# A layer-norm and projection stage re-ordered by token tiles, indexer logits taken in halves, and two sums waited for by eighths

## The chip, the cores and the metric

The kernel runs as one program on one core of one Trainium2 chip. The metric is the device time of one execution in microseconds. The profile is one further execution, taken by the hardware profiler. Its engines are PE (TensorE; PEld is its weight load), DVE (VectorE), ACT (ScalarE), POOL (GpSimd) and SP (SyncE, which here issues DMAs only).

## What is computed

```python
h = concat([meta (16 tokens), x (512 frames), padding]);  h = layernorm(h, ln_in_g, ln_in_b)
p = h @ w_in                     # columns: indexer, latent, RWKV operands, queries, two gates
A: score = sum_h w_h * relu(q_idx_h @ LN(k_idx));  keep the 128 best keys of each query
   attention over the kept latents RMS(c_kv), through w_uk and w_uv
B: RWKV-7 time mixing (token shift, decay, delta-rule scan), normed, plus a bonus, gated
mixed = sigmoid(g_A) * (A @ w_pa) + sigmoid(g_B) * (B @ w_pb)
h1 = layernorm(2**0.25 * h + mixed @ w_o)
out = layernorm(2**0.25 * h1 + PEER(h1))      # 8 heads, product keys, 16 of 16384 experts each
```

All of it is float32. The output holds the 512 frames; the 16 meta tokens are dropped from it. A meta token is a key for every frame, and its own queries are not needed.

## The kernel before

The stages run one after the other, with a barrier of all engines between them: `project`, `attend`, `scan_chunks`, `join`, `peer`. The order on each engine is written out by hand, and semaphores tie the engines together. Each engine works through its own list in order, so what stands behind a waiting instruction waits too.

**`project`.** The tokens lie in five tiles: 16 meta tokens, then four tiles of 128 frames. DVE takes the moments of all tiles (L315 to L321), ACT the roots (L484), DVE the reciprocals and the normalised rows (L322 to L328), each step for all five tiles before the next step. PE then turns a tile into columns (L599 to L612), DVE and ACT apply gain and shift to four of its eight blocks each (`whole`, L339 and L501; two buffers), ACT copies the result into `hT_hl` part 0 (`high_h`, rounded to the matmul's type) and DVE writes what the rounding lost into part 1 (`low_h`, semaphore `hT_low`). PE waits for all five (L613), makes the eight rows of the indexer's head weights (`wi`, L617 to L621), and then 40 column tiles of `w_in`, in pairs. A column tile is 128 output columns for all tokens. Its weights are split in the same way: ACT copies (`high`, L480), POOL subtracts (`low`, L297), two buffers. Each column tile is 16 products with the high weights (both parts of h, L632) and 8 with the low ones (L637). For column tiles 0 to 23 each product runs as two matmuls of 264 tokens (`pair`, 48 matmuls); for the gates, tiles 24 to 39, as one of the 512 frames (`gate_pair`, 24 matmuls). The order of the column tiles is: 0 to 3 the indexer's queries, 4 its key, 5 the latent, 6 to 19 the RWKV operands, 20 to 23 the queries, 24 to 39 the gates.

After column tile 5 come the sums for the indexer's key (`ki`) and the latent (`ckv`) over partitions, as products with ones (L668), between which DVE squares (L363, L367) and ACT takes roots (L549). After tiles 9, 11, 13 and 17 (`LOGITS_AFTER`) PE makes the indexer logits of one tile of 128 queries against the keys that it may see (144, 272, 400, 528), eight heads in a row, into two pairs of banks (L672 to L681). ACT applies relu into two buffers (L560), DVE adds the heads up with their weights (L387, L390) and then finds the 128 best keys in 16 rounds of `max` and `match_replace` (L396 to L400). PE's logits of head n wait for the relu of head n-2 (bank), ACT's relu n for DVE's use of relu n-2 (buffer). After the fourth tile DVE makes the token shift (L408 to L417) and the rest of the RWKV operands; ACT's squashing (L575) and PE's low-rank products (`lows`) wait for it.

**`join`.** PE multiplies the branches by `w_pa` (eight column blocks) and `w_pb` (eight). DVE multiplies each block by its gate into `gates` (L1509). When all sixteen are done, one DVE instruction adds the two halves (L1529), and PE starts on `w_o` (L1486).

**`peer`.** ACT copies the eight blocks of h1T into `h_hl` part 0 (L1843), DVE subtracts (L2056, `h_low`), then ACT makes the high weights of the first three tiles of the stream (L1850) and POOL the low ones (L1825). PE waits for all eight blocks of both parts (L1969) before its first tile (L1951, L1955). DVE multiplies the token rows by gain and shift (L2063) and ranks the product keys head by head (L2067 on).

## Time and profile before

| what | value |
|---|---|
| median of 3 timed runs | 2013.41 us (2011.8 to 2021.27) |
| the profiled execution's own time | 2007.64 us |
| its span, first to last instruction | 2005.9 us |
| granted TensorE clock, mean over the span | 0.967 of full speed |
| PE busy | 1879.4 us (94%) |
| DVE busy | 1534.1 us (76%) |
| `project` / `join` / `peer` in the span | 0 to 343 / 572 to 712 / 712 to 2006 us |

The span leaves out 1.7 us of the execution's own time. A busy share is an average over stages: which engine a stage waits for is read from that stage's rows. "Idle before" in square brackets behind a row is the time for which the engine had stood when the row began, and what released it.

### The profile page before, as it was taken

What the parts mean: (1) busy time and instruction counts of PE and PEld (TensorE: products, weight loads), DVE (VectorE), ACT (ScalarE), POOL (GpSimd) and SP (SyncE); (2) the same over time, 40 slices, a digit from 0 to 9 for tenths busy, and PEclk for the clock granted to TensorE, in tenths of its full rate; (3) what the DMA queues carried; (4) which work ended last, traced back from release to release, by engine and by line L of the source; (5) the groups of instructions that cost most, each with busy time, mean ns of one, the idle gap of its engine ahead of it and who ended that gap; (6) DMA issues with size and microseconds to landing.
All of it is one profiled execution on the core that took longest, in us unless ns stands there. A gap on an engine that the chain in (4) does not pass through costs nothing.

```text
span 2005.9 us, 34096 instructions
## 1 busy us (share of the span) xinstructions
PE 1879.4 (94%) x13250; PEld 1607.7 (80%) x13250; DVE 1534.1 (76%) x2826; ACT 763.0 (38%) x1113; POOL 606.2 (30%) x403
## 2 busy tenths in 40 slices
PE   5989999999998979999999999969999999999996
PEld 4978876568963469999999999958888878889995
DVE  6277994534554279999989999858888878879897
ACT  3222543733210043343356666523333333333332
POOL 2321334000000054555542222342223332245550
PEclk9988999989999989999999999979999999999998
DMA  3211222010050053443578889899999999989991
GB/s 129 74 54 52 89 100 94 1 43 4 4 210 0 0 184 128 139 136 128 173 262 316 319 313 324 299 402 354 362 363 371 349 359 353 372 307 344 371 355 63
DMA packets 173719, 416.53 MB, mean 208 GB/s; under 512 B 13952, under 2 KB 89216, under 8 KB 170384
## 3 DMA queue, kind: packets, MB, share of 16 engines
q1 hardware_dynamic: 119728, 256.16, 37.1%
q0 software_dynamic: 36864, 134.23, 17.7%
q10 hardware_dynamic: 16992, 24.26, 3.3%
q8 instruction: 95, 1.56, 0.3%
q14 instruction: 40, 0.33, 0.0%
HBM read 363.08 MB, written 51.51 MB: 207 GB/s over the span
## 4 chain that ended last, share of the span: by engine, by line
PE 44%; DVE 14%; DMA 4%; issue 1%; ACT 0%; SPq 0%; DVEq 0%; ACTq 0%
PE ps L2036 24%; PE ps L1951 11%; PE ps L1955 5%; PE ps L2009 3%; DMA gates<-dense_gates 2%; DVE is_place L2123 2%; DMA coef<-parked_gelu 2%; DVE is_place L2118 1%; DMA w_staged<-in_stream 1%; DVE picks L2126 1%; DVE top_at L2084 1%; DVE top_at L2093 1%; DVE s_head L2087 1%; DVE best_at L2084 1%; DVE best_at L2093 1%
## 5 line engine op out<-in xcount | busy, mean ns | idle before, releaser
L2036 PE MATMUL ps<-w_hl,coef_hl 128*128 128x512 f32 x2304 | 534.0, 392 | 16.6 <-DVE coef_hl L2210 16.6
L2036 PEld LDWEIGHTS ps<-w_hl,coef_hl 128*128 128x128 f32 x2304 | 433.1, 188 | 110.7 <-DVE coef_hl L2210 18.1
L1951 PE MATMUL ps<-h_hl,w_hl 128*128 128x384 f32 (+1 forms) x2304 | 447.3, 346 | 15.5 <-DVE h_hl L2056 8.8
L1951 PEld LDWEIGHTS ps<-h_hl,w_hl 128*128 128x128 f32 x2304 | 406.8, 190 | 29.6 <-issue 9.0
L1566 POOL DMA_INDIRECT gathered_rows<-in_u_rows,pick_index x128 | 162.8, 1272 | 375.1 <-DVE pick_hidden L1576 355.5
L1885 ACT ACTIVATE w_hl<-w_staged 128x1024 fp32r<-128x1024 f32 x143 | 152.2, 1064 | 241.7 <-PE ps L2036 153.9
L1566 POOL DMA_INDIRECT gathered_rows<-in_v,pick_index x128 | 165.8, 1295 | 234.5 <-DVE h_tok L1585 196.9
L1955 PE MATMUL ps<-h_hl,w_hl 128*128 128x384 f32 (+1 forms) x1152 | 230.0, 340 | 0.0
L1955 PEld LDWEIGHTS ps<-h_hl,w_hl 128*128 128x128 f32 x1152 | 203.5, 188 | 5.0
L1825 POOL TENSOR_TENSOR w_hl<-w_staged,w_hl 128x1024 fp32r<-128x1024 f32 x64 | 162.6, 2544 | 136.8 <-ACT w_hl L1850 111.4
L1585 DVE SCALAR_TENSOR_TENSOR h_tok<-gathered_rows,pick_hidden,h_tok 128x1024 f32<-128x1024 f32 x128 | 164.0, 1281 | 6.7 <-DVE h_tok L1585 0.5
L632 PE MATMUL ps<-hT_hl,w_hl 128*128 128x264 f32 (+1 forms) x1024 | 168.6, 323 | 0.0
L2179 DVE TENSOR_TENSOR w_hl<-w_staged,w_hl 128x1024 fp32r<-128x1024 f32 x130 | 157.8, 1219 | 12.4 <-ACT w_hl L1885 12.4
L297 POOL TENSOR_TENSOR w_hl<-w_staged,w_hl 128x1024 fp32r<-128x1024 f32 x40 | 102.9, 2572 | 212.4 <-ACT w_hl L480 212.4
L632 PEld LDWEIGHTS ps<-hT_hl,w_hl 128*128 128x128 f32 x1024 | 151.1, 199 | 14.3 <-issue 2.8
L1576 DVE CUSTOM_DVE_ANT_0 gathered_rows<-gathered_rows,h_tok 128x1024 f32<-128x1024 f32 x128 | 153.0, 1219 | 0.0
L1885 ACT ACTIVATE w_hl<-h1T 128x1024 fp32r<-128x1024 f32 x78 | 83.1, 1065 | 182.9 <-PE ps L2036 133.7
L2210 DVE TENSOR_TENSOR coef_hl<-coef,coef_hl 128x384 fp32r<-128x384 f32 x128 | 71.2, 556 | 52.2 <-ACT coef_hl L1921 52.1
L2206 DVE TENSOR_TENSOR coef<-coef,gates 128x384 f32<-128x384 f32 x128 | 70.9, 554 | 51.7 <-ACT coef L1927 19.3
L1856 ACT ACTIVATE h1T<-ps 128x384 f32<-128x384 f32 x102 | 50.0, 491 | 156.2 <-PE ps L1955 153.2
L1820 POOL IOTA count<- 128x16 f32 x1 | 0.1, 149 | 360.4 <-POOLq L111 360.4
L1900 ACT ACTIVATE lot<-ps 128x512 f32<-128x512 f32 x96 | 96.5, 1111 | 20.2 <-PE ps L2009 18.7
(315 smaller groups left out, 2517.4 us busy)
## 6 DMA issues: line engine op xcount, KB each, us to landing
w_staged<-in_stream SPq DMA_DIRECT2D x132, 512.0 KB
h1T<-in_v SPq DMA_DIRECT2D x66, 512.0 KB
w_staged<-in_v SPq DMA_DIRECT2D x62, 512.0 KB
dense_gates<-lot SPq DMA_DIRECT2D x24, 1024.0 KB
gates<-dense_gates SPq DMA_DIRECT2D x16, 1536.0 KB
w_staged<-in_w_in_t SPq DMA_DIRECT2D x40, 512.0 KB
parked_gelu<-h1T ACTq DMA_DIRECT2D x102, 192.0 KB
coef<-parked_gelu SPq DMA_DIRECT2D x102, 192.0 KB
```

What stands on the lines that cost most here:

```text
L297: nc.gpsimd.tensor_tensor(w_hl[:, j, 1, :], w_staged[:, j, :], w_hl[:, j, 0, :].bitcast(F32), ALU.subtract).then_inc(w_low, 1)
L632: nc.tensor.matmul(banks[b], w_hl[:, j, 0, P * k:P * (k + 1)], hT_hl[:, part, k, lo:hi], start=(k == 0 and part == 0), stop=False)
L1566: nc.gpsimd.indirect_dma_start(gathering["rows"][:, slot, :], None, table, bass.IndirectOffsetOnAxis(gathering["index"][:, column:column + ...
L1576: nc.vector.tensor_tensor_reduce(rows, rows, h_tok[:, 0, :], 1.0, 0.0, ALU.mult, ALU.add, gathering["hidden"][:, n:n + 1]).then_inc(gather ...
L1585: nc.vector.scalar_tensor_tensor(h_tok[:, 0, :], gathering["rows"][:, slot, :], gathering["hidden"][:, pick:pick + 1], h_tok[:, 0, :], ALU ...
L1825: nc.gpsimd.tensor_tensor(w_hl[:, j % RING, 1, :], staged[:, j % RING, :], w_hl[:, j % RING, 0, :].bitcast(F32), ALU.subtract).then_inc(w_ ...
L1885: nc.scalar.activation(w_hl[:, s % RING, 0, :], stage[place_of(s)], ACT.Copy).then_inc(w_high, 1)
L1900: nc.scalar.activation(lot[:, n % 2, :, FOUR * q:FOUR * (q + 1)].rearrange("p k n -> p n k"), ps[:, 4 + q, :].rearrange("p (n k) -> p n k" ...
L1951: nc.tensor.matmul(ps[:, bank, 0:width], w_hl[:, j % RING, 0, P * k:P * (k + 1)], h_hl[:, part, k, lo:SEQ], start=(k == 0 and part == 0), ...
L1955: last = nc.tensor.matmul(ps[:, bank, 0:width], w_hl[:, j % RING, 1, P * k:P * (k + 1)], h_hl[:, 0, k, lo:SEQ], start=False, stop=(k == KD ...
L2036: last = nc.tensor.matmul(ps[:, 2 + 2 * t + half, :], coef_hl[:, k % HLS, c, P * t:P * (t + 1)], w_hl[:, s % RING, v, 512 * half:512 * (ha ...
L2179: v_.tensor_tensor(w_hl[:, s % RING, 1, :], stage[place_of(s)], w_hl[:, s % RING, 0, :].bitcast(F32), ALU.subtract).then_inc(late_low, 1)
```

## The change

Nothing is computed differently for the frames. The order changes in `project`, `join` and at the start of `peer`.

1. **Token tiles.** DVE's and ACT's lists in the first stage go tile by tile (moments, root, normalised rows, gain and shift, high, low), with the tiles interleaved by hand. ACT takes a square root of a constant first. ACT's high weights of column tiles 0 and 1 and of `wi` stand between the tiles.
2. **Columns piece by piece.** Column tiles 0 and 1 are made for the frames alone, in two pieces: tokens 16 to 263 when three tiles' `hT_low` are there, tokens 264 to 527 when all five are. PE's turning of the last tile stands between the two first pieces. `wi` follows them. Column tiles 2 and 3 and 20 to 23 become `frames_pair` (one matmul of 512, the former `gate_pair`): the meta tokens' query columns are no longer made.
3. **Sums.** The sum of `ki` moves ahead of column tile 6, both sums of squares behind it, `ki` before `ckv`.
4. **Logits in halves.** Four heads follow the first column tile of a pair in `LOGITS_AFTER`, four the second, on PE and on ACT.
5. **Branch sums by eighths.** In `join` DVE adds the gated halves block by block (`mix`) between its gate products, and PE's first `w_o` product waits for one eighth at a time.
6. **h1 by eighths.** In `peer` PE's first tile waits for `h_low` block by block, and ACT makes the first high weights after four of its eight copies.

```diff
+            def moments(i):
+                n = TILES[i][1]
                 dve.wait_ge(x_landed[i], 16)
                 for c in range(2):
                     put(v_.bn_stats(stats[0:n, i, c, :], tok(i)[:, 512 * c:512 * (c + 1)]))
...
+                settle()
                 v_.bn_aggr(mv[0:n, i, :], stats[0:n, i, :, :]).then_inc(var_ready, 1)
...
+            moments(0)
+            moments(1)
+            normed(0)
+            moments(2)
+            normed(1)
+            normed(2)
+            dve.wait_ge(params_landed, 16)
+            whole_h(0)
+            moments(3)
+            whole_h(1)
+            low_h(0)
+            normed(3)
+            whole_h(2)
+            low_h(1)
+            moments(4)
+            low_h(2)
+            normed(4)
+            whole_h(3)
+            low_h(3)
+            whole_h(4)
+            low_h(4)
...
-            dve.wait_ge(tile_read, CT_CKV + 1 + 2)
-            v_.tensor_tensor(sq[:, 0, :], ckv, ckv, ALU.mult).then_inc(squared, 1)
-            dve.wait_ge(summed, 2)
+            dve.wait_ge(summed, 1)
             put(v_.scalar_tensor_tensor(in_halves(ki), ps[:, 2:4, 0:HALF], -1.0 / HD, in_halves(ki), ALU.mult, ALU.add))
             settle()
             v_.tensor_tensor(sq[:, 1, :], ki, ki, ALU.mult).then_inc(squared, 1)
+            dve.wait_ge(tile_read, CT_CKV + 1 + 2)
+            v_.tensor_tensor(sq[:, 0, :], ckv, ckv, ALU.mult).then_inc(squared, 1)
             dve.wait_ge(roots, 1)
...
+            dve.wait_ge(roots, 2)
+            put(v_.reciprocal(root[:, 0, :], root[:, 0, :]))
+            settle()
+            put(v_.scalar_tensor_tensor(ckv, ckv, par("kv_g"), root[:, 0, :], ALU.mult, ALU.mult))
...
+            nc.scalar.activation(std[:, NT:NT + 1], eps[:, 0:1], ACT.Sqrt)
+            def std_of(i):
+                n = TILES[i][1]
                 act.wait_ge(var_ready, i + 1)
                 nc.scalar.activation(std[0:n, i:i + 1], mv[0:n, i, 1:2], ACT.Sqrt, bias=eps[0:n, 0:1]
                                      ).then_inc(std_ready, 1)
-            high(0, 0, 1, free=False)
-            high(1, 1, 1, free=False)
-            act.wait_ge(wiw_landed, 16)
-            nc.scalar.activation(wi_hl[:, 0], wi_w[:, :, :], ACT.Copy).then_inc(wi_high, 1)
-            act.wait_ge(params_landed, 16)
...
+            std_of(0)
+            std_of(1)
+            std_of(2)
+            act.wait_ge(params_landed, 16)
+            whole_h(0)
+            high_h(0)
+            high(0, 0, 1, free=False)
+            std_of(3)
+            whole_h(1)
+            high_h(1)
+            act.wait_ge(wiw_landed, 16)
+            nc.scalar.activation(wi_hl[:, 0], wi_w[:, :, :], ACT.Copy).then_inc(wi_high, 1)
+            whole_h(2)
+            high_h(2)
+            high(1, 1, 1, free=False)
+            std_of(4)
+            whole_h(3)
+            high_h(3)
+            whole_h(4)
+            high_h(4)
...
+            def column(i, j):
+                high(i * 2 + (j + 2), j, i + 2)
+                act.wait_ge(tile_done, i * 2 + (j + 1))
+                nc.scalar.activation(in_halves(p_all[:, i * 2 + j, 1:PW]), ps[:, 4 + 2 * j:6 + 2 * j, 0:HALF], ACT.Copy
+                                     ).then_inc(tile_read, 1)
...
-            with act.Fori(0, INDEX) as i:
-                pair(i)
+            query_pair(1)
+            pair(INDEX - 1)
+            column(INDEX, 0)
...
+            column(INDEX, 1)
             for i in range(INDEX + 1, OPERANDS):
-                pair(i)
-                if i in LOGITS_AFTER:
-                    relus(LOGITS_AFTER.index(i))
-            pair(OPERANDS)
+                for j in range(2):
+                    column(i, j)
+                    if i in LOGITS_AFTER:
+                        relus(LOGITS_AFTER.index(i), range(4 * j, 4 * j + 4))
...
                 pe.wait_ge(hT_bank, 2 * i + 2)
                 pe.sem_inc(hT_read, 1)
+            def some_columns(j, lo, hi):
+                dst = ps[:, 4 + 2 * j, lo - META:hi - META]
+                pe.wait_ge(w_high, j + 1)
+                for k in range(KD):
+                    for part in range(2):
+                        nc.tensor.matmul(dst, w_hl[:, j, 0, P * k:P * (k + 1)], hT_hl[:, part, k, lo:hi],
+                                         start=(k == 0 and part == 0), stop=False)
+                pe.wait_ge(w_low, j + 1)
+                for k in range(KD):
+                    last = nc.tensor.matmul(dst, w_hl[:, j, 1, P * k:P * (k + 1)], hT_hl[:, 0, k, lo:hi],
+                                            start=False, stop=(k == KD - 1))
+                return last
+            for i in range(4):
+                turn(i)
+            pe.wait_ge(hT_low, 3)
+            some_columns(0, META, HALF)
+            turn(4)
+            some_columns(1, META, HALF)
             pe.wait_ge(hT_low, len(TILES))
+            some_columns(0, HALF, T).then_inc(tile_done, 1)
+            some_columns(1, HALF, T).then_inc(tile_done, 1)
             pe.wait_ge(wi_low, 1)
...
-            with pe.Fori(0, INDEX) as i:
-                pair(i)
+            frames_pair(1)
+            pair(INDEX - 1)
             pe.wait_ge(wi_taken, 1)
             for i in range(NT):
                 last = nc.tensor.transpose(ps[:, 0, HEADS * i:HEADS * (i + 1)], wi_by_head[:, P * i:P * (i + 1)],
                                            ident[0:HEADS, 0:HEADS])
             last.then_inc(wi_done, 1)
+            pe.wait_ge(tile_read, CT_KI + 1 + 2)
+            sums(pair_ones, ki, 2)
+            columns(INDEX, 0, [(0, HALF), (HALF, T)])
             pe.wait_ge(wi_copied, 1)
             pe.wait_ge(squared, 1)
+            sums(pair_ones, sq[:, 1, :], 2)
+            pe.wait_ge(squared, 2)
             sums(ones, sq[:, 0, :], 0)
-            sums(pair_ones, ki, 2)
-            pair(INDEX)
-            pe.wait_ge(squared, 2)
-            pe.wait_ge(roots, 1)
-            sums(pair_ones, sq[:, 1, :], 0)
+            columns(INDEX, 1, [(0, HALF), (HALF, T)])
             for i in range(INDEX + 1, OPERANDS):
-                pair(i)
-                if i in LOGITS_AFTER:
-                    pe.wait_ge(ki_ready, 1)
-                    logits(LOGITS_AFTER.index(i))
-            pair(OPERANDS)
-            pair(OPERANDS + 1)
+                for j in range(2):
+                    columns(i, j, [(0, HALF), (HALF, T)])
+                    if i in LOGITS_AFTER:
+                        pe.wait_ge(ki_ready, 1)
+                        pe.wait_ge(roots, 2)
+                        logits(LOGITS_AFTER.index(i), range(4 * j, 4 * j + 4))
+            frames_pair(OPERANDS)
+            frames_pair(OPERANDS + 1)
...
             pe.wait_ge(o_landed, 16)
-            pe.wait_ge(mixed_ready, 1)
             for i in range(NT):
...
                     for k in range(KD):
+                        if n == 0:
+                            pe.wait_ge(mixed_ready, k + 1)
                         last = nc.tensor.matmul(ps[:, n % 4, :], gates_a[:, k, P * i:P * (i + 1)],
                                                 w_o[:, k, 512 * half:512 * (half + 1)], start=(k == 0), stop=(k == KD - 1))
...
-            dve.wait_ge(branch_read, 2 * KD)
-            v_.tensor_tensor(gates_a, gates_a, gates_b, ALU.add).then_inc(mixed_ready, 1)
+            def mix(c):
+                dve.wait_ge(branch_read, KD + c + 1)
+                v_.tensor_tensor(gate(c), gate(c), gate(KD + c), ALU.add).then_inc(mixed_ready, 1)
+            for c in range(KD):
+                take_branch(KD + c)
+                if c:
+                    mix(c - 1)
+            mix(KD - 1)
...
-            for j in range(3):
+            for k in range(KD):
+                nc.scalar.activation(h_hl[:, 0, k, :], h1T[:, k, :], ACT.Copy).then_inc(h_high, 1)
+                if k == 3:
+                    high(0, 0, 1, free=False)
+            for j in range(1, 3):
                 high(j, j, 1, free=False)
...
                 for k in range(KD):
+                    if first:
+                        pe.wait_ge(h_low, k + 1)
                     for part in range(2):
...
-            pe.wait_ge(h_high, KD)
-            pe.wait_ge(h_low, KD)
```

## Rows read from the trace of the kernel before

**Rows 1.** The page: shares of the chain that ended last.

```profile
PE 44%; DVE 14%; DMA 4%; issue 1%; ACT 0%; SPq 0%; DVEq 0%; ACTq 0%
```

**Rows 2.** Windows (length, busy by engine, granted clock, DMA): last three tiles; columns 0-5; last third.

```profile
20.50:29.10 8.60, 1.07 (x9) 0.87 (x10) 8.19 (x14) 7.00 (x15) 0.83 (x1) 0.79 0.32 115
36.10:71.60 35.50, 35.50 (x291) 35.34 (x289) 2.14 (x2) 8.38 (x11) 12.01 (x5) 1.00 0.20 71
...
229.20:341.50 112.30, 108.99 (x465) 86.52 (x464) 94.67 (x49) 55.45 (x62) 44.03 (x16) 1.00 0.30 102
```

**Rows 3.** Timeline, first stage (start, duration, engine, line, operands, count, idle before).

```profile
10.20 1.28 ACT L486 ACT_TABLE_LOAD   x1 [10.20 <-DVE mv L321]
...
16.61 4.72 POOL L297 TENSOR_TENSOR w_hl<-w_staged,w_hl 128x1024 fp32r<-128x1024 f32 x2
...
20.50 1.91 DVE L335 TENSOR_TENSOR hT_hl<-attended,hT_hl 128x1024 fp32r<-128x1024 f32 x1
...
25.15 1.49 ACT L506 ACTIVATE h1T<-ps,params 128x128 f32<-128x128 f32 x4
...
27.81 1.23 DVE L335 TENSOR_TENSOR hT_hl<-h1T,hT_hl 128x1024 fp32r<-128x1024 f32 x1 [0.19 <-ACT hT_hl L499]
...
29.09 7.18 PE L619 MATMUL ps<-hT_hl,wi_hl 128*8 128x512 f32 x24 [6.33 <-DVE hT_hl L335]
```

**Rows 4.** Timeline, PE: two successive gate tiles of 512 frames.

```profile
287.38 3.87 PE L632 MATMUL ps<-hT_hl,w_hl 128*128 128x512 f32 x16
...
292.95 3.87 PE L632 MATMUL ps<-hT_hl,w_hl 128*128 128x512 f32 x16
```

**Rows 5.** Timeline, PE: from the end of column tile 5 to tile 9.

```profile
75.80 1.16 PE L668 MATMUL ps<-work,ones 128*128 128x264 f32 x4 [3.88 <-DVE work L363]
...
90.99 1.05 PE L668 MATMUL ps<-work,pair_ones 128*128 128x264 f32 x4
...
97.72 4.09 PE L632 MATMUL ps<-hT_hl,w_hl 128*128 128x264 f32 x32
```

**Rows 6.** Windows: the four stretches of logits, one for each tile of queries.

```profile
103.70:110.35 6.65, 3.68 (x18) 2.72 (x17) 3.69 (x7) 3.37 (x9) 2.35 (x1) 0.78 0.31 114
...
124.02:131.94 7.92, 5.31 (x18) 2.88 (x17) 4.27 (x7) 4.11 (x9) 2.34 (x1) 0.75 0.25 91
...
145.10:155.74 10.64, 6.96 (x17) 2.68 (x17) 8.72 (x22) 4.86 (x9) 2.35 (x1) 0.82 0.22 74
...
180.80:191.63 10.83, 9.16 (x33) 5.82 (x32) 6.01 (x7) 5.60 (x9) 2.34 (x1) 0.74 0.23 75
```

**Rows 7.** Timeline, PE and DVE: logits, the column tile behind them, ends of best-key searches.

```profile
103.70 0.52 PE L679 MATMUL ps<-arena 64*128 64x144 f32 x4
...
105.66 0.69 PE L679 MATMUL ps<-arena 64*128 64x144 f32 x4 [1.44 <-ACT decay L560]
...
110.35 5.91 PE L632 MATMUL ps<-hT_hl,w_hl 128*128 128x264 f32 x32
...
149.85 0.11 DVE L403 MEMSET h1T<- 64x64 f32 x1
...
183.09 1.75 PE L679 MATMUL ps<-arena 64*128 64x512 f32 x8 [1.01 <-ACT decay L560]
...
218.69 0.11 DVE L403 MEMSET h1T<- 64x64 f32 x1
```

**Rows 8.** Timeline, `join`: the last gate product, the sum, PE's restart.

```profile
641.57 0.69 DVE L1509 TENSOR_TENSOR arena<-ps,arena 128x512 f32<-128x512 f32 x1 [2.74 <-PE ps L1454]
642.29 4.42 DVE L1529 TENSOR_TENSOR arena<-arena 128x4096 f32<-128x4096 f32 x1
...
655.66 0.69 DVE L1542 SCALAR_TENSOR_TENSOR h_tok<-h_tok,ps 128x512 f32<-128x512 f32 x1 [8.95 <-PE ps L1486]
```

**Rows 9.** Timeline, start of `peer`: PE's first tile and DVE's first ranking.

```profile
719.01 5.28 PE L1951 MATMUL ps<-h_hl,w_hl 128*128 128x512 f32 x16 [8.75 <-DVE h_hl L2056]
...
744.16 1.65 DVE L2081 MAX8 top<-s_head 128x8 f32<-128x128 f32 x8 [0.86 <-ACT s_head L1877]
```

More of the change, by code:

```diff
@@ L336, in low_h, with whole_h @@
                                  hT_hl[:, 0, :, t0:t0 + n].bitcast(F32), ALU.subtract).then_inc(hT_low, 1)
-            for i, (t0, n) in enumerate(TILES):
+            def whole_h(i):
+                n = TILES[i][1]
                 dve.wait_ge(hT_bank, 2 * i + 1)
@@ L547, in root_of, with relus @@
             def root_of(n, bank, scale, e):
-                act.wait_ge(summed, (1, 3)[n])
+                act.wait_ge(summed, (3, 2)[n])
                 nc.scalar.activation(in_halves(root[:, n, :]), ps[:, bank:bank + 2, 0:HALF], ACT.Sqrt, bias=eps[:, e:e + 1],
                                      scale=scale).then_inc(roots, 1)
-            def relus(i):
+            def relus(i, heads):
                 w = WIDTH[i]
-                for h in range(HEADS):
+                for h in heads:
                     n = HEADS * i + h
@@ L598, in _, with turn @@
             pe.wait_ge(consts_made, 2)
-            for i, (t0, n) in enumerate(TILES):
+            def turn(i):
+                n = TILES[i][1]
                 pe.wait_ge(ln_done, i + 1)
@@ L670, in sums, with logits @@
                 last.then_inc(summed, 1)
-            def logits(i):
-                for h in range(HEADS):
+            def logits(i, heads):
+                for h in heads:
                     n = HEADS * i + h
@@ L1398, in join @@
         gate = lambda c: gates[:, c, :]
-        gates_a, gates_b = gates[:, 0:KD, :], gates[:, KD:2 * KD, :]
+        gates_a = gates[:, 0:KD, :]
         pb_landed, o_landed = sem("w_pb_landed"), sem("w_o_landed")
@@ L1525, in _ @@
             v_.tensor_tensor(y, y, out_gate[:, :, META:T], ALU.mult).then_inc(ob_ready, 1)
-            for n in range(2 + PAIRS, 2 * KD):
+            for n in range(2 + PAIRS, KD):
                 take_branch(n)
-            dve.wait_ge(branch_read, 2 * KD)
-            v_.tensor_tensor(gates_a, gates_a, gates_b, ALU.add).then_inc(mixed_ready, 1)
+            def mix(c):
[6 more added lines that the diff above has]
+            mix(KD - 1)
             def take_turned(i):
@@ L1841, in _ @@
                 act.sem_inc(act_parked[j], 16)
-            for k in range(KD):
-                nc.scalar.activation(h_hl[:, 0, k, :], h1T[:, k, :], ACT.Copy).then_inc(h_high, 1)
             def high(s, j, landings, free=True):
@@ L1941, in _, with tile @@
             pe.sem_inc(tile_done, 1)
-            def tile(s, j, bank, width, low, before):
+            def tile(s, j, bank, width, low, before, first=False):
                 pe.wait_ge(w_high, s + 1)
@@ L1976, in _ @@
                     if m < 2:
-                        tile(s, j, tile_bank(m, True), SEQ, (w_low, s + 1), [(q_copied, i * 4 + (2 * r + m + 1))])
+                        tile(s, j, tile_bank(m, True), SEQ, (w_low, s + 1), [(q_copied, i * 4 + (2 * r + m + 1))], first=j == 0)
                         continue
```

50 lines of the change are left out of this document (20 added, 30 removed).

## The prediction

> **What bounds the kernel now.** I read the chain of waits first, then windows stage by stage, then the timeline at each edited place. The chain gives PE 44% and DVE 14% [rows 1]; PE is busy 94% of the span, so time is won only where PE stands idle or runs at the half clock while something late holds it. In steady columns it does neither: columns 0 to 5 keep PE busy for all of 35.50 us at granted clock 1.00, 5.92 us a column tile [rows 2]. So I looked for stretches where it does. There are five. Until 29.04 us the first stage waits for DVE's last `low` [rows 3]. Behind column tile 5 PE waits 3.88 us for a square [rows 5]. The four stretches of logits run at clock 0.74 to 0.82 with PE busy about half to 85% [rows 6]. In `join` one addition of 4.42 us stands between the last gate product and `w_o` [rows 8]. At `peer` PE waits 8.75 us for the last `low` of h1 [rows 9]. The change touches all five; each is costed from its own rows.
>
> **Token tiles and pieces.** DVE is the bound here: in the last 8.60 us, three tiles' columns, it is busy for 8.19 [rows 2]. The change gives it the same instructions in another order, so its list can't end much before 29.04. It can save the table load of 1.28 that stands behind the first moments [rows 3]. It can lose where POOL now falls between DVE's tiles: while POOL made its lows (4.72 for two) the same DVE instruction took 1.91 instead of 1.23 [rows 3]. POOL makes three such results, so I charge 3 x 0.7 = 2.1, and the list ends at 29.04 - 1.28 + 2.1 = 29.9. Two tiles at 2.87 [rows 2] stand behind the third `hT_low`: it comes at 24.2. Column tile 0's first piece is 24 matmuls of 248 tokens: 5.92 / 48 x 248/264 = 0.116 each, 2.8 us, plus the cold start. `wi` shows the cold start's price: 7.18 [rows 3], against 5.57 for 24 matmuls as wide at full clock (the distance of two gate tiles [rows 4]), so 1.6. The piece ends at 28.6. The fifth tile's turn is queued behind it on PE, some 1.1; then whole, high and low, which took 25.15 to 29.04 in the old order, 3.9 [rows 3]: `hT_low` 5 is there at 33.6, 4.6 later than before, but PE fills that time with tile 1's first piece (29.7 to 32.5). Second pieces 2 x 2.96, `wi` 5.57: column tile 2 begins at 45.1, where before it began at 36.10 + 2 x 5.92 = 47.9. **-2.8**. Bounds: with no lock and the pieces wholly under DVE's work -8; with every lock doubled, and the pieces waiting for weights, 0.
>
> The Trainium skill (SBUF — State Buffer, section "SBUF: two separate sides") calls the port pair that VectorE and GpSimd share an exclusive lock: who starts first has it for a whole instruction and the other blocks. The trace agrees (1.91 against 1.23). If a DVE instruction waited out a whole POOL one each time, 2.36 instead of 0.7, the list would end 5 us later and this term be about +2; (b) below holds that case.
>
> **Column tiles 2 and 3** as matmuls of 512: 5.57 instead of 5.92 each, **-0.7** [rows 2, 4]. Tiles 20 to 23 save as much each, but behind them stands what waits for DVE's squashing, which doesn't come earlier for it: 0, or -1.4 if it does.
>
> **Sums.** From 71.92 (75.80 less the idle of 3.88) to 97.72, where tile 9 begins, 25.8 us went to three column tiles, the sums, the wait and a half-clocked start [rows 5]. Afterwards `ki`'s sum needs only ACT's copy of tile 4, and a column tile covers each DVE square: three tiles x 5.92, sums 1.05 + 2 x 1.05, and 0.2 of waits, 21.1. **-4.7** (-4 to -5.5: PE may lose a wait of 1 where `ki`'s square is late).
>
> **Logits in halves.** The four stretches last 6.65, 7.92, 10.64 and 10.83, together 36.0 [rows 6]. Three of the column tiles behind them start at half clock; one took 5.91 for the 32 matmuls that take 4.09 at full clock [rows 7, 5]: some 4.8 in all. Together 40.8. Of a half, PE must wait only for two relus. The first four heads of the first stretch were issued by 106.35, 2.65 after its start; those of the last by 184.84, 4.0 after [rows 7, 6]; the two between gave 3.1 and 3.5. Eight halves: 2 x (2.65 + 3.1 + 3.5 + 4.0) = 26.5. To be added: ACT's relus wait for buffers that DVE is late to read, because it is still finding the last tile's best keys (until 149.85 [rows 7] while the third stretch had begun at 145.10 [rows 6]); ACT's next `high` is queued behind that relu, and PE's column behind the `high`. I charge 4.2 for the third tile, 0.2 for the second, and one more fall of the clock, 1.6: 32.5. The gain is 8.3 on PE. DVE's search ends with the last stretch: before at 218.69, 27.1 behind the end of the fourth stretch (191.63), and that distance stays, so **-8.5** (0, if DVE's search is the chain and the halves only shift waits, to -16, if all relus hide). From there the token shift, the squashing and the gates move along: PE is busy for 108.99 of 112.30 [rows 2].
>
> **Branch sums by eighths.** PE stood from 641.57, when DVE took its last gate product, to the end of the addition at 646.71 [rows 8]. Afterwards eight additions of 0.55 (4.42 / 8) fall into DVE's gaps of 2.74 between gate products, and PE needs the last eighth only as the eighth of eight products: 5.2 gone. `w_o` doesn't start cold either. DVE's first use of it came 8.95 after the sum; gate blocks, four products each, came every 2.74 + 0.69 = 3.43, so eight products at that rate take 6.9 [rows 8]: 2.0 more. **-7.2** (-5.2, if it starts cold all the same, to -7.5).
>
> **h1 by eighths.** PE stood 8.75 for the last of eight `low` blocks [rows 9] and could start some blocks earlier. But what counts next is DVE's ranking, on the chain from there, and it stood only 0.86 for its scores [rows 9]; behind that the limit is DVE's own scaling of rows. **-0.8** (-1.4, if the scaling also comes earlier, to +1.4, if waits by block keep PE cold for longer: the cold start cost its first 16 matmuls 5.28 - 3.87 = 1.4 [rows 9, 4]).
>
> Sum: -2.8 - 0.7 - 4.7 - 8.5 - 7.2 - 0.8 = **-24.7** on 2007.64, so 1982.9. The median of the runs is 5.8 above the profiled execution: **1988.7**.
>
> **Rivals.** (a) The pieces of 248 tokens run slowly. No matmul of this split type in the rows is narrower than 264. Plain float32 sums took 1.05 for four half products, two to a product of 264, 0.5 a product [rows 5]; if 48 narrow matmuls ran at 0.42 to 0.5, each first piece would take 10 to 12 instead of 2.8. Then wi would end at 58 to 60 and the stage lose 10 to 12 instead of winning 2.8: about 2002. For it: the old cut, 264 + 264, is as narrow as the kernel goes. Against it: nothing in the rows ties rate to width.
>
> (b) The early terms don't come. DVE's searches are the chain through the logits and the locks eat the token tiles: -4.7 - 7.2 - 0.8 = -12.7, 2000.7. For it: the third stretch waited for DVE already. Against it: PE idled for its relus also in the first stretch, when DVE had nothing to search.
>
> (c) Slower. There are now eight short pauses where there were four, behind column tiles 8 to 13, 16 and 17. If PE falls to the half clock at each and stays there through the next column tile, a tile takes 48 x 0.22 = 10.6 instead of 5.9 (a partly cold one lost 5.91 - 4.09 = 1.8 [rows 7, 5]). Eight tiles x 4.7 = 38 eat the sum: +13, 2027; it decides from six cold tiles on. For it: the clock did fall in all four stretches (0.74 to 0.82 [rows 6]). Against it: a half pauses PE for about 2, and in the last third, where PE also stands 3.3 in all, the clock stayed at 1.00 [rows 2].
>
> The Trainium skill (TensorE: Matmul & The Clock Gate, section "A second HAM failure mode: psum-queue depth-cycling") speaks for (c): there short idle times between groups of matmuls make the clock swing, and throughput is lost in re-warming. No row here shows it for pauses as short as these.
>
> (d) Better: no locks, no late relus: -8 - 0.7 - 5 - 14 - 7.4 - 1 = -36, 1977.
>
> **How the numbers follow.** My forecast 0.52, (a) 0.18, (b) 0.17, (d) 0.08, (c) 0.05. The likeliest is 1989; its own range is 1981 to 1996. To leave out no more than 2 in 10 the range takes in (a) and (b) up to 2004 and most of (d): 1976 to 2004. No change within 0.5%, some 10 us, can be told from none: the bound is 2003.3. My forecast, (d), most of (b) and six tenths of (a) lie below it: 0.85; same 0.10, slower 0.05.
>
> **What would show it.** Column tile 2 beginning near 45 in the profile; narrow matmuls at 0.12 each. PE never over 1.5 idle before a sum. Each half of logits under 4.5, granted clock over 0.85 between 90 and 210, DVE's last search ending about 17 us earlier than at 218.69 (2.8 + 0.7 + 4.7 + 8.5). In `join` under 1.5 between the last gate product's end and the first `w_o` product. At `peer` the first ranking under 1 earlier, relative to the stage's start. Wrong would make it: matmuls of 248 at 0.4, DVE lows over 2 us in the first stage, or a clock near 0.5 across whole column tiles behind the halves.

## The result

The changed kernel takes 2002.63 us in the median of 11 runs (1995.43 to 2008.81), the kernel before 2013.41 (2011.14 to 2022.65). The ratio is 0.9947, its 95% interval 0.9931 to 0.9963: faster by 10.7 us. That is about the half per cent that the prediction took as its bound, and the interval reaches to both sides of it. The forecast was 1989, 24.7 below; the time lies inside the range, and the gain is under half of it. The profiled execution took 2005.58 itself, 3 above the median.

The projection stage up to the sums came nearly as drawn up. PE's timeline of the changed kernel (start, duration, line, operands, count, idle before):

```profile
29.00 2.07 PE L673 MATMUL ps<-hT_hl,w_hl 128*128 128x248 f32 x16
...
44.35 3.84 PE L707 MATMUL ps<-hT_hl,w_hl 128*128 128x512 f32 x16
...
88.05 0.52 PE L754 MATMUL ps<-arena 64*128 64x144 f32 x4
...
90.63 4.16 PE L707 MATMUL ps<-hT_hl,w_hl 128*128 128x264 f32 x32
...
99.24 5.68 PE L707 MATMUL ps<-hT_hl,w_hl 128*128 128x264 f32 x32
...
139.78 4.64 PE L754 MATMUL ps<-arena 64*128 64x400 f32 x8 [5.34 <-ACT decay L609]
144.35 5.35 PE L707 MATMUL ps<-hT_hl,w_hl 128*128 128x264 f32 x32
...
167.31 5.69 PE L707 MATMUL ps<-hT_hl,w_hl 128*128 128x264 f32 x32
...
177.15 1.75 PE L754 MATMUL ps<-arena 64*128 64x512 f32 x8 [1.01 <-ACT decay L609]
```

Matmuls of 248 tokens run at the full rate (0.13 each). Column tile 2 begins at 44.35 (47.9 before, 45.1 forecast), and column tile 8 ends at 88.05, where before it ended at 97.72 [rows 5]: -9.7, forecast -8.2. The collision that the prediction gave as a sign of being wrong did come once: of DVE's lows, 1.23 alone, one took 3.27 and one 1.93 beside POOL, and DVE's list ended at 32.8 instead of 29.9, but PE had the first pieces to do meanwhile. A half of logits costs PE 2.6 to 4.0, but for the sixth, which with its waits takes 9.9 (134.4 to 144.35); all eight together 32.4. Three column tiles behind halves start at half clock (5.68, 5.35 and 5.69 for 32 matmuls that take 4.09 [rows 5]), another 4.4. The forecast of 32.5 held 1.6 for this. The last logits end at 178.9, before at 191.7. On DVE less comes of it. Its timeline, the beginnings of second halves and the end of the last search:

```profile
98.60 3.30 DVE L411 SCALAR_TENSOR_TENSOR decay<-decay,wi_tok 128x144 f32<-128x144 f32 x4 [5.37 <-ACT decay L609]
...
177.13 4.57 DVE L411 SCALAR_TENSOR_TENSOR decay<-decay,wi_tok 128x528 f32<-128x528 f32 x4 [6.27 <-ACT decay L609]
...
207.25 0.11 DVE L424 MEMSET h1T<- 64x64 f32 x1
```

DVE waits for second halves, and its last search ends 11.4 earlier than at 218.69 [rows 7], not 17: 28.4 behind the last logits, where before it was 27.1. PE is then 16 ahead (its first low-rank product comes at 213.05 instead of 229.2), and ACT, which must wait for DVE's token shift, holds it up (ACT and PE, same columns):

```profile
210.31 0.65 ACT L627 ACTIVATE arena<-arena 64x528 f32<-64x528 f32 x1 [5.41 <-DVEq L438]
...
216.41 2.05 PE L731 MATMUL ps<-arena,lora 64*128 64x264 f32 x8 [1.33 <-ACT decay L591]
...
218.39 5.55 PE L707 MATMUL ps<-hT_hl,w_hl 128*128 128x512 f32 x16
```

The column tile behind starts at half clock (5.55 for 16 matmuls that take 3.87 [rows 4]), and the stage ends 12 earlier. In its last third the same 465 matmuls take 116.25, at a mean clock of 0.97, that took 112.30 at 1.00 [rows 2] (window, columns as there): 4.0 of the 16 are lost here.

```profile
213.00:329.25 116.25, 112.17 (x465) 88.63 (x464) 98.24 (x50) 56.70 (x64) 47.51 (x16) 0.97 0.28 98
```

In `join` the wait is gone: PE goes on from the last branch product to `w_o` while DVE still adds (PE and DVE):

```profile
636.46 13.90 PE L1564 MATMUL ps<-w_o,arena 128*128 128x512 f32 x32
636.66 0.69 DVE L1587 TENSOR_TENSOR arena<-ps,arena 128x512 f32<-128x512 f32 x1 [2.15 <-PE ps L1531]
637.27 1.28 DVE L1609 TENSOR_TENSOR arena<-arena 128x512 f32<-128x512 f32 x2
```

PE no longer stands before the first `w_o` product, and the last transposes behind `w_o` begin 12.1 earlier (697.02 instead of 709.16), in a stage that began 5.0 earlier: -7.1.

At `peer` it went wrong (DVE's lows of h1, POOL's first low of the weights, PE's first tile, the first ranking):

```profile
702.37 2.50 DVE L2142 TENSOR_TENSOR h_hl<-h1T,h_hl 128x512 fp32r<-128x512 f32 x4 [2.82 <-ACT h_hl L1944]
...
705.97 2.38 POOL L1911 TENSOR_TENSOR w_hl<-w_staged,w_hl 128x1024 fp32r<-128x1024 f32 x1 [3.01 <-ACT w_hl L1933]
706.14 4.89 PE L2040 MATMUL ps<-h_hl,w_hl 128*128 128x512 f32 x12 [7.15 <-ACT w_hl L1933]
706.44 8.60 DVE L2142 TENSOR_TENSOR h_hl<-h1T,h_hl 128x512 fp32r<-128x512 f32 x4 [1.58 <-ACT h_hl L1944]
...
715.09 1.22 PE L2040 MATMUL ps<-h_hl,w_hl 128*128 128x512 f32 x2 [2.03 <-DVE h_hl L2142]
...
738.22 1.65 DVE L2167 MAX8 top<-s_head 128x8 f32<-128x128 f32 x8 [9.71 <-ACT s_head L1964]
```

Four lows of h1 take 2.50; the next four, under POOL's lows of the weights, 8.60. From ACT's first copy of h1T to the first ranking it is now 36.5, before 31.2. So much is lost where the change put work. More is lost where it put none. The scan has the same instructions; a window of 35 us in it, at the same place of the work, first of the changed kernel, then of another profile of the kernel before (length, busy by engine and instructions, granted clock, DMA):

```profile
440.00:475.00 35.00, 33.05 (x778) 31.21 (x776) 14.15 (x36) 8.42 (x21) 0.00 (x0) 0.80 0.01 3
```

```profile
453.00:488.00 35.00, 32.92 (x977) 30.98 (x977) 16.23 (x42) 10.15 (x25) 0.00 (x0) 0.99 0.02 4
```

PE is busy for 33 in both, but at a granted clock of 0.80 it gets through 778 matmuls, at 0.99 through 977. Behind the ranking, too, this profile is slower than that of the kernel before, by 4 (1247.4 against 1243.7 in the table below). But a second profile of the changed kernel has 1241.2 there, so that can't be put down to the change.

### The profile page after: what moved, and what is told of

Its sections match the earlier page's. It is cut to its first block, busy times and chain, and to the rows that moved or that the text cites. A ratio compares the mean times of both kernels' runs of the same rounds, so it can differ in the third digit from the quotient of the medians.

```text
span 2003.7 us, 33792 instructions
## 1 busy us (share of the span) xinstructions
PE 1882.9 (94%) x13106; PEld 1605.0 (80%) x13106; DVE 1542.3 (77%) x2833; ACT 763.0 (38%) x1114; POOL 606.3 (30%) x403
## 4 chain that ended last, share of the span: by engine, by line
PE 40%; DVE 15%; DMA 7%; issue 1%; ACT 1%; SPq 0%; DVEq 0%; ACTq 0%
PE ps L2122 21%; PE ps L2040 11%; PE ps L2044 6%; DMA gates<-dense_gates 4%; PE ps L2095 3%; DVE is_place L2209 2%; DMA coef<-parked_gelu 2%; DVE is_place L2204 1%; DMA w_staged<-in_stream 1%; DVE picks L2212 1%; DVE top_at L2170 1%; DVE top_at L2179 1%; DVE s_head L2173 1%; DVE best_at L2170 1%; DVE best_at L2179 1%
## 5 line engine op out<-in xcount | busy, mean ns | idle before, releaser
L1652 POOL DMA_INDIRECT gathered_rows<-in_u_rows,pick_index x128 | 162.4, 1268 | 378.2 <-DVE pick_hidden L1662 358.5
L1671 DVE SCALAR_TENSOR_TENSOR h_tok<-gathered_rows,pick_hidden,h_tok 128x1024 f32<-128x1024 f32 x128 | 164.0, 1282 | 6.3
L707 PE MATMUL ps<-hT_hl,w_hl 128*128 128x264 f32 (+1 forms) x864 | 158.9, 342 | 0.0
L707 PEld LDWEIGHTS ps<-hT_hl,w_hl 128*128 128x128 f32 x864 | 135.9, 198 | 20.0 <-issue 3.4
```

The source lines that it names most:

```text
L707: nc.tensor.matmul(banks[b], w_hl[:, j, 0, P * k:P * (k + 1)], hT_hl[:, part, k, lo:hi], start=(k == 0 and part == 0), stop=False)
L1652: nc.gpsimd.indirect_dma_start(gathering["rows"][:, slot, :], None, table, bass.IndirectOffsetOnAxis(gathering["index"][:, column:column + ...
L1671: nc.vector.scalar_tensor_tensor(h_tok[:, 0, :], gathering["rows"][:, slot, :], gathering["hidden"][:, pick:pick + 1], h_tok[:, 0, :], ALU ...
```

## The experiments

The kernels were built from the changed kernel, if nothing else is said. Ratios are to the kernel before, run beside each, with 95% intervals; the runs were made on at least four chips, so kernels are better compared by ratio than by time. "changed" in the table is the run reported above. The stretches, one profile each, are worked out from the traces: first `w_uk` matmul, from there to the first matmul of `join`, to ACT's first copy in `peer`, to the first ranking, to the last expert product. In all twenty the scan has the same instructions, but for the transposes that four of them add.

```
kernel           ratio   95% interval     w_uk at  to join  to copy  to rank  to last
before           1                          346.8    225.5    140.7     31.2   1243.7
before_again     1.0002  0.9984 - 1.0021    348.1    227.7    142.5     32.5   1242.7
before_peer_new  1.0020  1.0007 - 1.0033    349.2    225.5    140.7     36.8   1246.6
before_late6     1.0048  1.0023 - 1.0073    348.4    232.5    144.6     32.5   1246.5
before_late12    1.0038  1.0018 - 1.0059    347.1    231.7    141.9     32.4   1249.6
changed          0.9947  0.9931 - 0.9963    334.8    232.5    134.4     36.5   1247.4
after_again      0.9930  0.9910 - 0.9951    336.7    233.5    137.1     36.6   1241.2
peer_old         0.9912  0.9885 - 0.9939    337.9    233.5    134.7     32.6   1244.1
peer_pool_late   0.9941  0.9924 - 0.9959    336.5    226.2    134.5     32.7   1249.0
join_old         0.9990  0.9974 - 1.0006    337.9    233.9    140.7     36.5   1246.9
halves_old       0.9959  0.9945 - 0.9973    339.1    234.0    134.4     36.5   1244.0
stage_only       0.9930  0.9917 - 0.9943    334.1    226.1    141.8     32.4   1241.6
halves_only      0.9941  0.9918 - 0.9965    335.6    231.9    142.0     32.4   1242.5
join_only        0.9928  0.9908 - 0.9949    338.3    233.6    134.4     32.6   1240.4
peer_only        0.9987  0.9970 - 1.0004    334.0    226.6    144.7     36.3   1242.9
late6            0.9932  0.9908 - 0.9956    338.4    230.0    134.6     32.6   1239.3
late12           0.9924  0.9900 - 0.9947    338.0    229.8    134.6     31.1   1247.4
best1            0.9941  0.9919 - 0.9962    339.0    226.1    134.5     32.6   1242.4
lows_later       0.9896  0.9881 - 0.9912    338.0    234.5    134.6     32.4   1244.1
lows_join        0.9946  0.9927 - 0.9965    338.9    234.7    134.7     32.4   1243.1
```

**after_again**: no edit.

> The changed kernel once more. From the first attention matmul to the first join matmul nothing was edited; in the first profile it took 235.8 us against 228.8 of the kernel before, with the same matmuls at half clock in two stretches. Theory 'chance': these falls of the clock come and go between executions, so this profile gives between 228 and 237 and need not repeat 235.8; rival 'phase': the earlier start of the stage causes them, then it is 235 to 237 again. Time 2000 to 2005 by both.

2002.83; the stretch to `join` is 233.5, where the first profile has 232.5 (the expectation counts from a matmul 3.3 earlier). That is for 'phase', but one repetition doesn't exclude 'chance', whose range takes it in.

**peer_old**: sixth part undone.

```diff
-                if k == 3:
-                    high(0, 0, 1, free=False)
-            for j in range(1, 3):
+            for j in range(3):
                 high(j, j, 1, free=False)
...
-                    if first:
-                        pe.wait_ge(h_low, k + 1)
...
+            pe.wait_ge(h_high, KD)
+            pe.wait_ge(h_low, KD)
```

> The changed kernel with h1's waits and ACT's order at the start of peer as in the kernel before. From ACT's first copy of h1T to DVE's first ranking the kernel before took 31.2 and the changed one 36.5. Theory 'collision' (ACT makes the first high weights earlier, POOL's lows of the weights start earlier and DVE's last four lows of h1 run under them, 8.6 instead of 2.5): back to 31 here, and the time 5 to 6 below the changed kernel. Rival 'cold waits' (PE, waiting by blocks, stays at half clock): also 31 here, so this run only sizes the part. Rival 'hidden': the distance returns but the time stays within 2, since ranking is not what the end hangs on.

Ranking 32.6 behind the copy; 2000.46, by the ratios 4 to 7 below the changed kernel (0.9912 against 0.9930 and 0.9947). The intervals overlap; with the other three pairs of kernels below it is clear that the edit was a loss.

**peer_pool_late**: only the collision removed.

```diff
+            pool.wait_ge(h_low, KD)
             with pool.Fori(0, BY_POOL // 8) as i:
```

> The changed kernel, only that POOL waits for all eight lows of h1 before its first low of the weights; ACT's order and PE's waits by blocks stay. Theory 'collision': DVE's eight lows take 5 again, first ranking 29 to 31 behind ACT's first copy, time 5 to 7 below the changed kernel and not above peer_old. Rival 'cold waits': PE still waits by blocks, so ranking stays at 35 to 37 and the time with the changed kernel.

DVE and POOL in this kernel, and the first ranking:

```profile
701.72 2.50 DVE L2143 TENSOR_TENSOR h_hl<-h1T,h_hl 128x512 fp32r<-128x512 f32 x4 [1.44 <-ACT h_hl L1945]
...
704.47 8.08 POOL L1911 TENSOR_TENSOR w_hl<-w_staged,w_hl 128x1024 fp32r<-128x1024 f32 x3 [6.10 <-DVE h_hl L2143]
```

```profile
729.78 1.64 DVE L2168 MAX8 top<-s_head 128x8 f32<-128x128 f32 x8 [0.51 <-DVE h_tok L2150]
```

The lows take 2.50 again and the ranking comes 32.7 behind the copy, although PE still waits by blocks: the late ranking came from the collision, not from cold waits. But the time, 2002.68, is no better than the changed kernel's. POOL now falls on later instructions of DVE. Here a small one behind a ranking, with POOL's low beside it, and then the same instruction in peer_old:

```profile
781.17 2.41 POOL L1911 TENSOR_TENSOR w_hl<-w_staged,w_hl 128x1024 fp32r<-128x1024 f32 x1 [3.76 <-ACT w_hl L1934]
...
781.22 2.41 DVE L2197 TENSOR_SCALAR split_at<-best_at 128x64 uint32<-128x64 uint32 x1
```

```profile
789.52 0.20 DVE L2195 TENSOR_SCALAR split_at<-best_at 128x64 uint32<-128x64 uint32 x1
```

By the 97th MAX8 of `peer` DVE is 164.0 behind ACT's first copy, in peer_old 158.5, in the changed kernel 162.4. PE feels it: its first matmul with `coef_hl`, with which the second half of the stage begins, comes 634.1 behind the copy here and 634.7 to 636.3 in the five profiles with parts 1 to 3 and the sixth, but 628.9 to 630.9 in the nine with parts 1 to 3 and without it. On the kernel before it is 632.6 to 634.9 without (four profiles) and 639.9 with. So the sixth part makes the stage some 5 longer, with either order of POOL.

**join_old**: one addition, as before.

```diff
-            for c in range(KD):
-                take_branch(KD + c)
-                if c:
-                    mix(c - 1)
-            mix(KD - 1)
+            dve.wait_ge(branch_read, 2 * KD)
+            v_.tensor_tensor(gates_a, gates_a, gates[:, KD:2 * KD, :], ALU.add).then_inc(mixed_ready, 1)
...
-                        if n == 0:
-                            pe.wait_ge(mixed_ready, k + 1)
```

> The changed kernel with one addition of all branch halves, as in the kernel before. Theory (my term): 5.2 of wait return between the last gate product and w_o, and 1.9 in a cold start: 7 slower than the changed kernel. Rival 'given back': the stage's later barrier or the weights of peer hide most of it, 0 to 3 slower.

`join` takes 6.3 longer by its own rows, as forecast. By the medians the run takes 11.6 more than after_again, by the ratios 10 with some 6 either way: that more than the stage's price is lost is not shown.

**halves_old** and **best1**: the eight logits of a tile in a row; or those of the fourth tile alone, behind the first tile of its pair (with peer_old).

```diff
-                    if i in LOGITS_AFTER:
...
-                        logits(LOGITS_AFTER.index(i), range(4 * j, 4 * j + 4))
+                if i in LOGITS_AFTER:
...
+                    logits(LOGITS_AFTER.index(i), range(HEADS))
```

> The changed kernel with the eight logits of a tile of queries in a row again, behind the second column tile of the pair; all else stays. My step (the end of DVE's last search follows the end of the logits on PE): the last search ends 8 later than the changed kernel's 205.4, the stage's end follows, and the time is 8 above it. Rival 'DVE is the chain' (halves start DVE's adding a column tile earlier, but then it waits for the second half, 5.37 and 6.27 in the first and last tile): the last search ends 0 to 2.5 later, the stage's end 0 to 3 later, time 0 to 3 above the changed kernel, although PE's logits cost 6 to 9 more.

> The changed kernel with the start of peer as in the kernel before, and with all eight heads of the fourth tile of queries behind the first column tile of its pair; the other three tiles stay in halves. Theory 'DVE is the chain': DVE doesn't wait 6.27 for the second half, its last search ends about 5 earlier (200), PE's first low-rank products keep the clock, and the first attention matmul comes 3 to 6 earlier than 335 to 338: time 1993 to 1997 with the 4 to 5 that peer's old start gives. Rival 'PE is the chain': the whole row costs PE 5 more and the time is that of peer_old or above, 2000 to 2004.

In halves_old DVE waits 9.46 before the first head of the first tile instead of 5.37 in its middle, and its last search ends only 1.7 later than in the changed kernel (207.25):

```profile
208.95 0.11 DVE L424 MEMSET h1T<- 64x64 f32 x1
```

The run takes 2008.1, 5 more, by the ratios 4 with some 5 either way. In best1 DVE's last search ends at 204.58, 2.8 earlier than in peer_old (forecast 5), but PE's first low-rank product comes at 219.82, 6.7 later. The stage ends no earlier (339.0), and the time is 2003.34, as its rival has it: what DVE gains PE loses. Neither theory alone holds.

**before_peer_new** and **before_again**: the sixth part alone on the kernel before; the kernel before once more.

> The kernel before with the start of peer of the changed kernel alone (PE's waits by blocks, ACT's first high weights after four copies). Theory 'collision': DVE's last four lows of h1 take 8 to 9 instead of 2.5, first ranking 36 to 37 behind ACT's first copy instead of 31.2, and the time is 4 to 6 above the kernel before. My term: 0.8 below it. Rival 'hidden': ranking late, time within 2.

> The kernel before once more, for its profile. From the first w_uk matmul to the first join matmul it took 225.5 in the first profile; the changed kernel and three of its variants took 232.5 to 233.9, one 226.2, all with the same instructions there. Theory 'chance': both lengths occur for either kernel, so this one may be 233. Rival 'phase': 225 to 227 again.

before_peer_new takes 2019.24: slower by 0.2% (0.07 to 0.33), 4 us; ranking 36.8 behind the copy, as 'collision' has it. The stretch to `join` is 225.5 in before_peer_new and 227.7 in before_again.

**late6, late12, before_late6, before_late12**: some 1 to 3 us, by estimate, of useless work on PE ahead of the scan, in peer_old and in the kernel before.

```diff
+                if tt == 0:
+                    for _ in range(6):
+                        nc.tensor.transpose(ps[0:P, 0, 0:P], vT[:, 0, 0:P], g["ident"][:, :])
```

> peer_old (the changed kernel with the start of peer as before) with six more transposes on PE, about 1.5, before the first ones of the scan; their results are overwritten. In the scan the kernel before and its variants kept the clock in three of three profiles (225 to 228 from w_uk to join), the changed kernel and its variants lost it at 109 and 133 behind w_uk in five of seven (232 to 234), with the same instructions. Theory 'timing' (where the stage's pauses fall decides): one of the two delayed kernels comes to 227 to 229, its own delay included, and its time 4 to 6 below peer_old. Rival 'work': the fall has to do with what ran before and not with when; both stay at 234 to 237 and cost what they add.

> As late6 with twelve transposes, about 3. Theory 'timing': one of the two, this or late6, has 227 to 230 from w_uk to join. Rival 'work': 235 to 238 in both.

> The kernel before with the same six transposes ahead of the scan, for its profile. Theory 'timing': in this one or in before_late12 the stretch from w_uk to join grows by 7 more than the delay, to 233 to 237. Rival 'work': 227 to 229 here and 228 to 231 there.

> As before_late6 with twelve. Theory 'timing': 233 to 238 in this or in the other. Rival 'work': 228 to 231.

The same 35 us in before_late6:

```profile
453.50:488.50 35.00, 33.09 (x779) 31.25 (x777) 14.11 (x36) 8.34 (x21) 0.00 (x0) 0.80 0.01 3
```

The added work brings the changed kernel's picture (0.80, 779 matmuls) into the kernel before, which gets slower by 0.4 to 0.5%, 8 to 10. The timed runs show it too: their mean granted clock is 0.959 (5 runs) and 0.960 (8), that of the kernel before beside them 0.965 (20). The stretch itself grows by 4 to 7, to 232.5 and 231.7, between what the two theories gave; where the rest of the 8 to 10 goes isn't shown. In peer_old the same work costs nothing in the median (2000.55 and 1999.38), by the ratios 2 to 4, within noise; its stretch falls from 233.5 to 230, what was added included, but the time doesn't fall by the 4 to 6 that 'timing' forecast. Nothing but these transposes is different. They are a delay and also work on PE just ahead of the scan, and the runs don't tell the two apart. It isn't the start alone: with parts 1 to 3 the stretch is 226 in the profiles where `w_uk` begins at 334.0, 334.1, 336.5 and 339.0, and 232 to 235 in those where it begins at 334.8, 335.6, 336.7 and 337.9 to 339.1.

**lows_later**: peer_old with the low-rank products behind one more pair of gate tiles (PE's side; ACT's list follows it).

```diff
+            frames_pair(KEPT)
             lows(0, 4)
-            frames_pair(KEPT)
-            lows(4, 8)
             frames_pair(KEPT + 1)
+            lows(4, 8)
+            frames_pair(KEPT + 2)
             lows(8, 12)
```

> peer_old with the low-rank products one pair of gate tiles later on PE and ACT, the squashing behind both query pairs. In the changed kernel PE waits 1.33 between them, since ACT had stood 5.41 for DVE's token shift, and the column tiles behind them start at half clock (5.55 and 5.10 for 16 matmuls that take 3.87). Theory 'PE ran ahead of DVE' (PE came 16 earlier to these products, DVE 11): no wait over 1 and no half-clocked tile there, the first w_uk matmul 3 to 5 earlier than peer_old's 338 (327.4 in time of the span); the total 2 to 5 lower if the scan doesn't take it back. Rival 'DVE's norms are the chain behind': DVE waits for the norms that come 11 later, and the stage ends within 1 of peer_old's.

The lowest ratio of all, 0.9896 (0.9881 to 0.9912), time 1996.3. But the interval overlaps that of peer_old (0.9885 to 0.9939), so a gain by this edit isn't shown. The stage that was edited shows none (338.0), and its clock falls still:

```profile
229.15 2.49 PE L731 MATMUL ps<-arena,lora 64*128 64x264 f32 x8 [0.92 <-ACT decay L591]
231.57 5.10 PE L707 MATMUL ps<-hT_hl,w_hl 128*128 128x512 f32 x16
```

The wait of 1.33 is gone, one of 0.92 stands, and the tile behind is cold. The profile is of its slowest run (2003.41), so where the others are faster isn't seen. The theory isn't borne out.

**stage_only, halves_only, join_only, peer_only, lows_join**: parts 1 to 3 alone, and with one of the parts 4 to 6 each; lows_later without halves.

> The kernel before with the token tiles, the pieces, the frames' pairs and the sums alone (no halves, no eighths). My terms for these parts: -2.8 - 0.7 - 4.7 = -8.2 at the first column tile behind the sums, and the same at the stage's end (343.5 of before to 335). Theory 'DVE carries it': DVE's last search ends 9 to 10 earlier (207), the stage's end 8 to 10. Time 2004 to 2007 if nothing behind the stage changes; theory 'timing': the scan takes 232 to 234 instead of 226, and the time is 2009 to 2013.

> stage_only (2000.8) with the logits in halves, join and peer as in the kernel before. My term: 8.5 lower, 1992. Theory 'DVE is the chain': the projection stage's end stays where it is, time 1999 to 2003. Theory 'timing' (a shift anywhere moves the clock's falls in the scan and later waits by up to 7): 1996 to 2008, with the difference found in the scan or behind the ranking, not in the stage that was edited.

> stage_only with the branch sums by eighths alone. By the stage's own rows (join 141.8 there, 134.5 in the kernels with eighths) 6 to 7 lower: 1994. Theory 'timing': up to 7 of it taken back behind, 1994 to 2001.

> stage_only with h1 by eighths alone. By the collision (ranking 36.5 behind ACT's first copy instead of 32.4): 4 to 5 higher, 2005. Theory 'timing': 2002 to 2010. My term: 2000.

> lows_later (1996.3) without the halves: token tiles, pieces, sums, branch sums by eighths and the low-rank products one pair later. Theory 'DVE is the chain': halves are worth nothing, 1994 to 1999. My term: 8.5 higher, 2005.

stage_only, 2000.83, is as fast as the whole change, and faster than either of its theories had it; its stretch to `join` is 226.1. The other four took 2004.13, 2000.46, 2011.61 and 2003.24: my terms missed halves_only and join_only (1992 and 1994), and peer_only is 11 above stage_only instead of 4 to 5. In stage_only's projection stage the last logits and DVE's last search (PE and DVE):

```profile
176.59 4.08 PE L754 MATMUL ps<-arena 64*128 64x512 f32 x16 [0.67 <-ACT decay L609]
...
207.77 0.11 DVE L424 MEMSET h1T<- 64x64 f32 x1
```

On top of parts 1 to 3, parts 4 to 6 are now there in all eight combinations. The mean difference that each makes over the four states of the other two, from the ratios (for the change the mean of its 11 and 6 runs, 0.9941), times 2014:

```
parts 1 to 3 together (stage_only)   -14
part 4, halves     -3.6 -3.2 +0.6 +2.2   mean  -1
part 5, join       -9.9 -5.8 -5.6 -0.4   mean  -5
part 6, h1         +5.8 +9.9 +6.2 +11.5  mean  +8
```

Their sum is -12, as is the change by its 17 runs; that says little, since the means are made of the same eight ratios. A mean carries some 3 either way, a single difference twice that. lows_join, 2003.24, is 10 above lows_later: there the halves seem worth 10 with some 5 either way, in the combinations nothing. No sum of parts tells that.

## Why the forecast was wrong, point by point

**Parts 1 to 3: right in kind, and worth more.** Column tile 2, the sums and column tile 8 came within 1.5 of the forecast. The rows give -9.7 at column tile 8 and, in the four profiles without halves, -8 to -13 at the stage's end, the runs -14; forecast -8.2. Rival (a), slow narrow matmuls, is excluded by the rows.

**Halves: the step that failed is "The gain is 8.3 on PE".** (The term was then put down as -8.5.) I had 32.5 for the eight halves, one cold tile of 1.6 included; they took 32.4 and the cold tiles behind them 4.4, together 36.8. And I held them against 40.8 of the kernel before, cold tiles included; in stage_only, with whole rows behind parts 1 to 3, it is 39.5 (33.1 and 6.4). There the last logits end at 180.7, with halves at 178.9: some 2 gained on PE, 1 to 3 over all such profiles. "That distance stays" nearly held (27.1 behind the last logits in stage_only, 28.4 with halves, where DVE stands 6.27 for the last second half). So DVE's last search ends at 207.25 with halves and 207.77 without. By the stage's end the kernels with halves (334.8 to 338.4, eight profiles) and without (334.0 to 339.1, four) can't be told apart. Worth -1 and not -8.5. Rival (b) came near with its 2000.7, but by luck: it has the token tiles eaten by locks, and they came, and DVE's searches as the chain, where DVE in the end waits for PE.

**Join: right.** Some -7 by its stretch (134.4 to 137.1 with eighths, 140.7 to 144.7 without), -5 in the runs, with some 3 either way; forecast -7.2.

**h1: the step that failed is "what counts next is DVE's ranking, ... behind that the limit is DVE's own scaling of rows".** I moved one of ACT's copies and didn't follow what it releases: POOL's lows start at 705.97, in the middle of DVE's lows of h1, 2.50 becomes 8.60, PE waits for them and the ranking comes 4 to 5 late. The price was in the rows of the first stage [rows 3], where I charged it; here I charged nothing. +8 and not -0.8 (+4 on the kernel before). The profiles show some 5 of it at PE's first matmul with `coef_hl`. peer_pool_late takes away the first collision, but it too is late there, as POOL then falls on DVE's later instructions. The Trainium skill (SBUF — State Buffer, section "SBUF: two separate sides") says that of VectorE and GpSimd who starts first keeps the shared ports for a whole instruction. The trace agrees: four lows in 8.60 beside POOL, in 2.50 without it.

**The stage's last third: taken as moving along, +4.0.** DVE, 11 earlier, could not follow PE, 16 earlier.

**The scan: no term at all.** Nine of the thirteen undelayed profiles with parts 1 to 3 took 231.9 to 234.7 from `w_uk` to `join`, four 226, as the three undelayed profiles of the kernel before and its variant did (225.5 to 227.7): in most of them 5 to 7 given back, at a lower granted clock. I took the stages behind an edit to move along as blocks. What decides it stays open. Only the changed kernel and the kernel before were profiled twice, and the timed runs of one kernel differ as much: peer_old took 1986 at a mean clock of 0.971, and 1995 to 2003 at 0.958 to 0.964.

**Rival (c), cold column tiles,** came in part: of eight halves three are followed by a tile that starts at half clock, five are not (4.15 to 4.19 for 32 matmuls). The Trainium skill (TensorE: Matmul & The Clock Gate, section "A second HAM failure mode: psum-queue depth-cycling") has the clock swing with short idle times between groups; the rows agree for three of eight.

What stays open: why the parts don't add up, what decides the clock in the scan, and whether lows_later wins.

## What to carry to other kernels

An earlier start of one engine's step is also an earlier start of everything it releases: follow the released instructions to the engine they collide with, above all POOL's into a row of DVE's. Splitting a producer's work helps little where the consumer needs all parts: the last one counts, here 2 us earlier for eight halves. A term's price must be taken from rows as the other terms leave them. And where pauses stand in a stage, 1 to 3 us of work ahead of it can move it by 4 to 7 us through its clock: test small edits in several surroundings, and profile more than once, before crediting them.

## What the runs showed of the hardware

The granted clock in a stage of small matmuls is not fixed by its instructions: the same ones ran at 0.99 or at 0.80 over 35 us (977 or 778 matmuls). 1 to 3 us of added work on PE ahead of it made the stretch longer in one kernel (225.5 to 232.5) and, itself included, shorter in another (233.5 to 230).

Two small DVE instructions of peer_pool_late that began within 0.1 behind one of POOL's lasted as long as it: 2.41 beside 2.41, and 2.40 beside 2.43. Their fellows in peer_old took 0.20 and 0.18.
